# Turning raw x with the roots applied later by GpSimd, and recurrence gates as pairs of 64-row products

## What was changed

x is no longer scaled before it is turned. Raw x is turned, four token tiles to a PSUM bank per 128 channels, the norm's weight is applied as ScalarE and VectorE take the high and low part out, and the token's root is applied to what the projection gives. For the ten channel-major tiles of the first block GpSimd multiplies the stored tile by a row of roots, which goes through DRAM and comes back as a broadcast; for v it is the scale of ScalarE's copy; for the q and k projected ahead VectorE multiplies out of PSUM into a buffer, ScalarE copies the high part and GpSimd subtracts the low part. All loads of x are issued at once, with the first weights in two halves among them.

The gate products of a channel tile become two pairs: each product has 64 rows (one block), and its 128 columns hold both gates of that block. ScalarE's sigmoids become four of 64 partitions in place of two of 128.

The diff, cut to its core:

```diff
-        gate_w = sb("gate_w", [P, CT, 2, P])
-        gate_cur = sb("gate_cur", [P, 2, P])
+        gate_w = sb("gate_w", [P, CT, P])
+        gate_cur = sb("gate_cur", [P, P])
...
-            for c in range(2):
-                sp.dma_start(x_sb(c), io["x"][0][c * P:(c + 1) * P, :]).then_inc(x_in[c], 16)
             def load(col, n, c):
 
                 sp.wait_ge(w_free, n)
                 sp.dma_start(w_raw[:, c], w_cols[:, :, bass.ds(col, 2 * P)]).then_inc(w_in[c], 16)
 
-            for i in range(1, TT // 2):
-                for c in range(2):
-
-                    sp.wait_ge(x_in[c], i * 16)
-                    sp.dma_start(x_sb(i * 2 + c), io["x"][0][bass.ds(i * (2 * P) + c * P, P), :]).then_inc(x_in[c], 16)
-                if i == 1:
-                    load(3 * HALF, 1, 0)
+            for n in range(TT):
+                sp.dma_start(x_sb(n), io["x"][0][n * P:(n + 1) * P, :]).then_inc(x_in[n], 16)
+                if n in (0, 3):
+                    c = n // 3
+                    sp.dma_start(w_raw[:, 0, :, c * P:(c + 1) * P],
+                                 w_cols[:, :, 3 * HALF + c * P:3 * HALF + (c + 1) * P]).then_inc([w_first, w_in[0]][c], 16)
+            load(4 * HALF, 2, 1)
...
+            sp.wait_ge(root_ready, 1)
+            sp.dma_start(persist["root_d"].rearrange("(t p) -> p t", p=P), stat[:, 2, :], allow_slow_non_contiguous=True).then_inc(root_out, 16)
+            sp.wait_ge(root_out, 16)
+            sp.dma_start(root_rows, persist["root_d"].partition_broadcast(P)).then_inc(root_in, 16)
...
-                    half = slice(64 * b, 64 * b + 64)
-                    pool.dma_start(gate_w[half, :, g, half],
+                    at = QK * (g if b == 0 else 1 - g)
+                    pool.dma_start(gate_w[QK * b:QK * b + QK, :, at:at + QK],
                                    src[0].rearrange("(t b) i j -> b i t j", b=2)[b]).then_inc(gates_in, 16)
             pool.wait_ge(gates_in, 64)
-            with pool.Fori(0, CT) as t:
+            pool.wait_ge(root_in, 16)
+            for tile in range(10):
+                pool.wait_ge(proj_out, tile + 3)
+                pool.tensor_tensor(home[tile], home[tile], root_rows, ALU.mult).then_inc(rooted, 1)
+                t = tile - 1
+                if not 0 <= t < CT:
+                    continue
 
                 pool.wait_ge(gates_done, t + 1)
-                pool.tensor_copy(gate_cur[:, :, :], gate_w[:, bass.ds(t, 1)].rearrange("p o g j -> p (o g) j")).then_inc(cur_ready, 1)
+                pool.tensor_copy(gate_cur[:, :], gate_w[:, t]).then_inc(cur_ready, 1)
...
-            def square(i, c):
-                act.wait_ge(x_in[c], i * 16 + 16)
-                link(act.activation(junk[c][:, :], x_sb(i * 2 + c), ACT.Square,
-                                    accum_out=stat[:, 0, span(i * 2 + c, 1)]))
-                act.activation(stat[:, 1, span(i * 2 + c, 1)], stat[:, 0, span(i * 2 + c, 1)], ACT.Sqrt,
-                               bias=eps[:, 0:1], scale=1.0 / D).then_inc(root_ready, 1)
-
-            def high(i, c):
-                act.wait_ge(turned, i * 2 + (c + 3))
-                act.activation(hT_hi[:, :, span(i * 2 * P + c * P, P)],
-                               ps_t[c][:, :, :].rearrange("p a (k n) -> p (a k) n", n=P), ACT.Copy).then_inc(hi_out, 1)
+            def square(n):
+                act.wait_ge(x_in[n], 16)
+                link(act.activation(junk[n % 2][:, :], x_sb(n), ACT.Square, accum_out=stat[:, 0, n:n + 1]))
+
+            def high(half, k):
+                act.wait_ge(turned, half * KT + k + 1)
+                act.activation(hT_hi[:, k, half * HALF:(half + 1) * HALF], turn_banks[k % 4], ACT.Copy,
+                               scale=norm_col[:, k:k + 1]).then_inc(hi_out, 1)
...
-                link(act.activation(r_sb[:, :], ps_t[0][:, :, :].rearrange("p a n -> p (a n)"), ACT.Sigmoid,
-                                    bias=chan[:, t + 20:t + 21]))
-                act.activation(i_sb[:, :], ps_t[1][:, :, :].rearrange("p a n -> p (a n)"), ACT.Sigmoid,
-                               bias=chan[:, t + 24:t + 25]).then_inc(gates_read, 1)
+                halves = [slice(0, QK), slice(QK, P)]
+                for b in range(2):
+                    ins = act.activation(r_sb[halves[b], :], ps_t[b][halves[b], :, :].rearrange("p a n -> p (a n)"),
+                                         ACT.Sigmoid, bias=chan[halves[b], t + 20:t + 21])
+                link(ins)
+                for b in range(2):
+                    ins = act.activation(i_sb[halves[b], :], ps_t[b][halves[1 - b], :, :].rearrange("p a n -> p (a n)"),
+                                         ACT.Sigmoid, bias=chan[halves[b], t + 24:t + 25])
+                ins.then_inc(gates_read, 1)
...
+            square(0)
+            act.wait_ge(w_first, 16)
+            act.activation(w_hi[:, 0], w_raw[:, 0, :, 0:P], ACT.Copy).then_inc(w_hi_ready, 1)
+            square(1)
+            square(2)
+            act.wait_ge(norm_ready, 1)
+            for half in range(2):
+                for k in range(KT):
+                    if half == 0 and k == 4:
+                        act.wait_ge(w_in[0], 16)
+                        act.activation(w_hi[:, 1], w_raw[:, 0, :, P:2 * P], ACT.Copy).then_inc(w_hi_ready, 1)
+                    high(half, k)
+                if half == 0:
+                    for n in range(3, 6):
+                        square(n)
+            for n in range(6, TT):
+                square(n)
+            link(act.activation(stat[:, 1, :], stat[:, 0, :], ACT.Sqrt, bias=eps[:, 0:1], scale=1.0 / D))
+            act.sem_inc(squares_done, 1)
...
-            def scale(i, c):
-                dve.wait_ge(root_ready, i * 2 + (c + 1))
-                link(dve.reciprocal(stat[:, 2, span(i * 2 + c, 1)], stat[:, 1, span(i * 2 + c, 1)]))
-
-                dve.wait_ge(turned, i * 2 + (c + 1))
-                dve.scalar_tensor_tensor(out=xn_sb[c][:, :], in0=x_sb(i * 2 + c),
-                                         scalar=stat[:, 2, span(i * 2 + c, 1)],
-                                         in1=norm_w[:, :], op0=ALU.mult, op1=ALU.mult).then_inc(xn_ready, 1)
-
-            def low(i, c):
-                dve.wait_ge(hi_out, i * 2 + (c + 1))
-                at = span(i * 2 * P + c * P, P)
-                dve.tensor_tensor(hT_lo[:, :, at], ps_t[c][:, :, :].rearrange("p a (k n) -> p (a k) n", n=P),
-                                  hT_hi[:, :, at].bitcast(F32), ALU.subtract).then_inc(lo_out, 1)
-
...
+            dve.wait_ge(norm_turned, 1)
+            dve.tensor_copy(norm_col[:, :], turn_banks[3][:, 0:KT]).then_inc(norm_ready, 1)
+            dve.wait_ge(norm_ready, 1)
+            split_low(1, 0)
+            for half in range(2):
+                for k in range(KT):
+                    if half == 0 and k == 4:
+                        split_low(2, 1)
+                    low(half, k)
+            dve.wait_ge(squares_done, 1)
+            dve.reciprocal(stat[:, 2, :], stat[:, 1, :]).then_inc(root_ready, 1)
...
-            def turn(i, c):
-                pe.wait_ge(xn_ready, i * 2 + (c + 1))
-
-                pe.wait_ge(lo_out, i * 2 + (c + 1))
-                for k in range(KT):
-                    last = pe.transpose(ps_t[c][:, k // 4, (k % 4) * P:(k % 4 + 1) * P],
-                                        xn_sb[c][:, k * P:(k + 1) * P], ident[:, :])
+            def turn(half, k):
+
+                pe.wait_ge(lo_out, half * KT + k + 1)
+                for n in range(4):
+                    if k == 0:
+                        pe.wait_ge(x_in[half * 4 + n], 16)
+                    last = pe.transpose(turn_banks[k % 4][:, n * P:(n + 1) * P],
+                                        x_sb(half * 4 + n)[:, k * P:(k + 1) * P], ident[:, :])
                 last.then_inc(turned, 1)
 
             def part(n, c, h, ks):
                 for k in ks:
+                    pe.wait_ge(lo_out, 4 + h * KT + k + 1)
                     last = split_products(pe, [ps[c % 2][:, h, :]], w_hi[:, c % 2, k, :], w_lo[:, c % 2, k, :],
                                           [hT_hi[:, k, h * HALF:(h + 1) * HALF]],
                                           [hT_lo[:, k, h * HALF:(h + 1) * HALF]], k == 0, k == KT - 1)
                 return last
 
-            for n in range(TT):
-                turn(n // 2, n % 2)
-                if n > 3:
-
-                    pe.wait_ge(lo_out, TT // 2 + 2)
-                    pe.wait_ge(w_lo_ready, n // 2 - 1)
-                    part(n // 2 - 1, n // 2 - 2, 0, range(4 * (n % 2), 4 * (n % 2) + 4))
-            pe.wait_ge(lo_out, TT + 2)
+            pe.wait_ge(norm_in, 16)
+            pe.transpose(turn_banks[3][:, 0:KT], norm_rows, ident[0:KT, 0:KT]).then_inc(norm_turned, 1)
+            pe.wait_ge(norm_ready, 1)
+            for k in range(4):
+                turn(0, k)
+            pe.wait_ge(w_lo_ready, 1)
+            for k in range(KT):
+                part(1, 0, 0, [k])
```

(125 more changed lines are left out.)

12 lines of the change are left out of this document (5 added, 7 removed).

## The computation

```python
def rms_norm(x, w, eps=NORM_EPS):
    xf = x.astype(jnp.float32)
    y = xf * lax.rsqrt(jnp.mean(xf * xf, axis=-1, keepdims=True) + eps)
    return (y * w.astype(jnp.float32)).astype(x.dtype)

# recurrent branch, xc = causal conv of width 4 over xr, plus conv_b
    xb = xc.reshape(b, s, N_RNN_BLOCKS, RNN_BLOCK)
    r = jax.nn.sigmoid((jnp.einsum('bsni,nij->bsnj', xb, w_r).reshape(b, s, c) + b_r).astype(jnp.float32))
    i = jax.nn.sigmoid((jnp.einsum('bsni,nij->bsnj', xb, w_i).reshape(b, s, c) + b_i).astype(jnp.float32))
...
# the layer
        hn = rms_norm(x, mix_norm_w[l])
        proj = hn @ w_in[l]
        q, k, v, xr, gr = jnp.split(proj, splits, axis=-1)
...
        x = x + jnp.concatenate([att, rnn], axis=-1) @ w_out[l]
        hn = rms_norm(x, ffn_norm_w[l])
        x = x + hier_moe(hn, w_router_group[l], b_router_group[l], w_router_expert[l],
                         b_router_expert[l], w_exp_gate[l], w_exp_up[l], w_exp_down[l])
    return rms_norm(x, final_norm_w)
```

## The kernel as it stood

| what | value |
|---|---|
| time, median of 3 runs | 1110.12 us (1107.87 to 1110.39) |
| profiled execution, its own time | 1109.41 us |
| its span | 1107.7 us |
| PE busy | 1058.1 us (96%) |
| DVE busy | 854.5 us (77%) |
| ACT busy | 730.8 us (66%) |
| POOL busy | 137.1 us (12%) |
| PE busy in 0 to 10, 10 to 20, 20 to 30 us | 0.95, 6.58, 6.72 us |
| PE busy in 30 to 200 us | all of it |

### Its profile

The page is one execution under the profiler, slowest core; times in us unless marked ns, Lnnn a source line. Parts: engine busy times, 40 slices in busy tenths (PEclk is TensorE's granted clock), DMA queues, the critical chain, the costliest instruction groups (busy, mean ns, idle before and its releaser), DMA issues.

```text
span 1107.7 us, 15658 instructions
## 1 busy us (share of the span) xinstructions
PE 1058.1 (96%) x5257; PEld 863.7 (78%) x5257; DVE 854.5 (77%) x1212; ACT 730.8 (66%) x988; POOL 137.1 (12%) x158
## 2 busy tenths in 40 slices
PE   4999999999998799999999999999999999999994
PEld 3877777777786688878888888888888888888871
DVE  6375564136657777668999999999999999999996
ACT  6355573246558622236788888888888887888863
POOL 1000010000000100002251111212111121211010
PEclk9999999999999899999999999999999999999997
DMA  7111200000012643477989999999999999999797
GB/s 258 41 39 53 69 12 12 27 20 20 22 53 102 231 151 138 153 266 319 395 335 423 395 391 381 378 392 373 386 379 392 379 384 381 382 387 376 292 376 309
DMA packets 62955, 273.35 MB, mean 247 GB/s; under 512 B 13152, under 2 KB 27648, under 8 KB 42432
## 3 DMA queue, kind: packets, MB, share of 16 engines
q1 hardware_dynamic: 53424, 255.20, 60.0%
q0 software_dynamic: 9344, 17.06, 4.2%
q10 hardware_dynamic: 144, 0.52, 0.1%
HBM read 255.97 MB, written 33.55 MB: 261 GB/s over the span
## 4 chain that ended last, share of the span: by engine, by line
PE 61%; DVE 4%; DMA 1%; ACT 1%; issue 0%; SPq 0%; DVEq 0%; POOLq 0%; ACTq 0%
PE ps_moe L69 18%; PE ps_moe L71 18%; PE ps_moe L73 18%; PE ps_moe L1527 2%; PE ps_moe L1572 1%; PE ps_moe L1310 1%; DVE w_lo L1492 1%; DVE wout_lo L1094 1%; DVE qkvT L2034 1%; PE ps_moe L1300 1%; PE ps_moe L2014 0%; DMA y_second<-y_d 0%; DMA y_d<-y_sb,entries 0%; PE ps_moe L1323 0%; PE ps_moe L1293 0%
## 5 line engine op out<-in xcount | busy, mean ns | idle before, releaser
L1492 DVE TENSOR_TENSOR w_lo<-qkvT,w_hi 128x1024 fp32r<-128x1024 f32 x192 | 223.9, 1225 | 3.0 <-ACT w_hi L1488 0.6
L1488 ACT ACTIVATE w_hi<-qkvT 128x1024 fp32r<-128x1024 f32 x192 | 192.5, 1056 | 13.3 <-PE ps_moe L73 13.3
L69 PE MATMUL ps_moe<-w_hi,x_hi 128*128 128x512 f32 x520 | 163.6, 396 | 1.2 <-DVE x_lo L1545 1.1
L71 PE MATMUL ps_moe<-w_lo,x_hi 128*128 128x512 f32 x520 | 160.9, 391 | 0.0
L73 PE MATMUL ps_moe<-w_hi,x_lo 128*128 128x512 f32 x520 | 160.4, 390 | 0.0
L1492 DVE TENSOR_TENSOR w_lo<-gate_up,w_hi 128x1024 fp32r<-128x1024 f32 x128 | 148.2, 1226 | 2.1 <-ACT w_hi L1488 0.4
L1488 ACT ACTIVATE w_hi<-gate_up 128x1024 fp32r<-128x1024 f32 x128 | 126.5, 1056 | 4.9 <-PE ps_moe L73 4.9
L73 PEld LDWEIGHTS ps_moe<-w_hi,x_lo 128*128 128x128 f32 x520 | 97.6, 188 | 21.1
L71 PEld LDWEIGHTS ps_moe<-w_lo,x_hi 128*128 128x128 f32 x520 | 97.6, 188 | 21.0
L69 PEld LDWEIGHTS ps_moe<-w_hi,x_hi 128*128 128x128 f32 x520 | 95.1, 188 | 19.5 <-DVE x_lo L1545 1.3
L69 PE MATMUL ps_moe<-w_hi,h_hi 128*128 128x512 f32 x248 | 79.5, 401 | 0.0
(11 more groups left out here) (288 smaller groups left out, 1989.2 us busy)
## 6 DMA issues: line engine op xcount, KB each, us to landing
qkvT<-in_w_exp_gate SPq DMA_DIRECT2D x32, 1024.0 KB, 8.7
qkvT<-in_w_exp_up SPq DMA_DIRECT2D x32, 1024.0 KB, 16.0
gate_up<-in_w_exp_gate SPq DMA_DIRECT2D x32, 1024.0 KB, 8.9
gate_up<-in_w_exp_up SPq DMA_DIRECT2D x32, 1024.0 KB, 15.8
qkvT<-in_w_exp_down SPq DMA_DIRECT2D x16, 2048.0 KB, 15.9
down<-in_w_exp_down SPq DMA_DIRECT2D x16, 2048.0 KB, 15.7
hn_d<-qkvT SPq DMA_DIRECT2D x16, 512.0 KB, 3.7
w_raw<-in_w_in SPq DMA_DIRECT2D x6, 1024.0 KB, 5.8
```

What stands on the lines that cost most here:

```text
L69: nc_mm(o, lh, rh[h], start=start, stop=False)
L71: nc_mm(o, lh, rl[h], start=False, stop=False)
L1488: act.activation(two(w_hi, r), raw_unit(u, par), ACT.Copy).then_inc(q.split_high, 1)
L1492: dve.tensor_tensor(two(w_lo, r), raw_unit(u, par), two(w_hi, r).bitcast(F32), ALU.subtract).then_inc(q.split_low, 1)
```

## Forecast, written ahead of the run

TensorE, busy without a gap from 30 to 200 us, was taken to bound the stretch changed; 1110 - 8 (start) - 5 (gates) + 1 (new waits) left about 1097 to 1098 us; forecast 1097, range 1090 to 1105.

## Timing with the edit

The kernel needs nearly the same time, 0.4% more.

The changed kernel takes 1114.39 us (median; 1113.95 to 1115.21) against 1110.12 us: the ratio is 1.004, 95% interval 1.0031 to 1.005, so it is slower by 3 to 6 us. The profiled execution took 1115.21 us, its span is 1113.5 us.

What follows compares the result with a forecast made beforehand.

Steps and rivals of the forecast that it cites:

- The start: First projection: turning raw x lets it start 10 to 12 us earlier; about 3 us come back as later transposes; net 7 to 9.
- The gates: Gate products on TensorE: 32 records cost 14.4 us; fully overlapping pairs would save half, 7 us; 5 taken.
- 1 us for new waits: Term of the sum for the whole kernel: waits newly caused by the change add 1 us.
- off TensorE's path: Ten GpSimd multiplications (38 us spread over a hundred), four more sigmoids' worth of ScalarE time and attention's moved low parts don't delay TensorE.
- the forecast's price: Ten GpSimd multiplications of 128x1024: each at twice the 1.9 us of a single-input one, 38 us in all.
- The named way to a slower time: Four convolutions each some 6 us behind TensorE through roots' DRAM trip and slow GpSimd: about 1121 us; slower by over 0.3%: 0.07.

## Afterwards

### Why the prediction was wrong

**The main cause.** The change was forecast to take 13 us off and made the kernel 4 us slower (1110.12 to 1114.39 us). TensorE gained what was forecast and lost more at two places where it takes work in order: 7.2 us ahead of the first gate product, because the roots came back late, and 7.6 us ahead of the second tile of v, behind ScalarE's and VectorE's chain after the last gates. With the roots applied by VectorE out of PSUM and asked for 10 us earlier, both waits are gone and the same two ideas take the kernel from 1110 to 1095.5 us.

**The start, 7 to 9 us forecast: right in sum, partly by luck.** The first gate product could have started at 57.9 us, where it started at 63.8. That is 5.9 us, and 8.2 without the 2.3 us that the third weight tile now waits for VectorE, a wait the forecast did not have. Both parts were off and the errors offset: the fourth tile of x came at 12.8 us (10 to 12 forecast) and the projection started 9.7 us earlier (10 to 12 forecast), but the transposes moved behind the start cost only 1.5 us net (3 forecast), since the kernel before ran its first twelve products 0.43 us apart and the later ones 0.23, the changed kernel only its first few.

**The gates, 5 us forecast: right.** From one gate step to the next it was 25.2 us and is 23.9: 1.3 us four times, 5.2 us. The pairs overlap, though not to the 7 us of a full overlap; the 5 was a choice below that.

**The step that failed: "1 us for new waits".** This term measured about 20 us. Up to the second v tile: -8.2 for the start, -5.2 for the gates, +2.3 at the third weight tile, +7.2 at the first gate, +1.8 for that gate at the lower clock, +7.6 at the second v tile, in sum +5.5; TensorE was there 5.6 us later (164.78 against 159.2 us). Another 1.6 us went at the lower clock behind it, and attention gave 3.2 back, 2.6 of them as the waits for the one PSUM bank of the projection ahead went (1.8 and 0.8 us before, none after). That leaves TensorE 4.0 us late behind attention, and the medians differ by 4.3.

**Why the first wait was missed.** The forecast had the roots back at about 40 us, the convolution needing them at 45. They left only at 38.7 us, since two sums of squares stood behind the second half's copies; the store of 1,024 single numbers took 10.3 us to land and the broadcast of 512 KB another 4.6. How long this store takes was not reckoned with. With the roots' squares and reciprocal moved ahead, and nothing else, the store left at 29.1 us, the wait went and the time fell to 1110.2 us. The wait's length was not the late roots alone: 4.0 of the 7.2 us are the first convolution, 8.8 us beside GpSimd's products and 4.8 without them.

**Why the second wait was missed.** The forecast put the added sigmoids and GpSimd's work "off TensorE's path" without following what stands in order behind the last gates; and it counted four more sigmoids' worth of time, where there are eight (two more per channel tile, 1.12 us each). Between the last gates and the first scores ScalarE and VectorE form one chain: sigmoids, tanh, exp, a product, root, gelu, the last copy, the splits of q and k. The kernel before had 0.8 us to spare against it.

The change makes the chain longer, by 2.2 us as four sigmoids of 64 partitions take twice the time of two of 128, and by a late load of v weights (4.7 us of ScalarE idle) that waits for VectorE; and it makes TensorE arrive earlier, by the 1.3 us that the last gate step itself gained. 2.2 + 4.7 + 1.3 - 0.8 gives 7.4 of the 7.6 us. GpSimd's share is 3.2 of the late load's 4.7: with its multiplications left out ScalarE stood idle for 1.5 us and the wait was 4.4, and the pairs alone in the kernel before, without any root on GpSimd, show the same 1.5 and 4.4. With the gates and sigmoids undone in the changed kernel the same sum gives 3.9 - 0.8 = 3.1 us, and 3.1 were measured.

So a gain ahead of the chain turned into waiting: the pairs alone made the kernel before 1.7 us slower, with a new wait of 4.4 us and 2.5 us lost at the lower clock (granted 0.51) behind it, and gave about 4 us where the chain no longer bound. Moving only the copy moved the wait to the first scores (7.2 for 7.5 us) and left the time at 1110.8; moving the late load out of the chain cut the wait to 2.8 us and the time to 1103.1. The Trainium skill, TensorEngine Tiling (Array Packing), Performance Considerations, PSUM Bottleneck, says that tiling speeds up TensorE and not the emptying of PSUM. The traces agree, and here the emptying got slower: 3.6 to 1.99 us for the products, 2.24 to 4.48 us for the sigmoids that read them.

**GpSimd: the forecast's price was enough, its place was not.** A multiplication took 2.4 to 3.4 us, under the 3.8 allowed for, but each stood between a copy out of PSUM and the operation that wanted it, and VectorE beside it was slow: 2.86 us for an operation of 0.81, 3.24 for one of 1.23. Each of these ended 0.5 to 1.1 us after the GpSimd product beside it, as if it had stood still until then. The Trainium skill, GPSIMD Engine Reference, Specifications, says that GpSimd shares its SBUF interfaces with VectorE, to the cost of two-port modes and of operations with two SBUF inputs. The traces agree for the operation with two SBUF inputs (3.24 us); in which mode the one-input operation ran, no run here shows. The one product out of PSUM that met a GpSimd product kept its 1.22 us. The slowed operations are part of both waits, 4.0 us of the first and 2.0 us of the second. Where the chain has room they cost nothing: with the roots applied by VectorE, ten idle GpSimd products beside it changed the time by less than its interval (1096.3 against 1095.5 us).

**The named way to a slower time** had the right place and the wrong count: the roots' trip and GpSimd held the first convolution alone, by 7 us, not all four by 6. The wait at v was not in it.

**Left open.** The profiles' last scatter by GpSimd took 1.65, 2.0, 2.8 or 5.2 us with the same code, which moves the end by up to 3 us and makes up some 2 us of the difference between the two profiled spans. What sets it was not tried; the two profiles with the old start have 1.65 us and the eleven with the new one 2.0 to 5.2, so a part of it may come with the change. With the roots moved to VectorE several things went at once (GpSimd's products, ScalarE's copies, the order of the chain), so how the 14.7 us from 1110.2 to 1095.5 divide between them is not shown.

### What to carry to other kernels

When an engine that is always busy is to start earlier or do less, find the next place where it takes something in order from another engine, and how many microseconds that chain had to spare; the gain ends there. A small result that has to cross to other partitions through DRAM belongs at the head of the queue of work, and here a multiplication was cheapest where the data were copied out of PSUM anyway.

### What the runs showed of the hardware

A store of 4 KB from 128 partitions as single 4-byte numbers took 10.3 us to land (10.2 to 10.9 in all eleven profiles that have it), more than twice the 4.6 us of a broadcast load of 512 KB. ScalarE took 1.12 us for 64x1024 and 1.12 us for 128x1024. Beside a GpSimd product VectorE's one-input operation went from 0.81 to 2.86 us and a product of two SBUF tiles from 1.23 to 3.24, while the one product of a PSUM and an SBUF tile that met one kept 1.22 us. After standing idle for 4.4, 7.2 and 7.6 us TensorE was granted 0.51, 0.50 and 0.51 of its clock for the next 3 to 5 us, and its first v products came 0.43 us apart in place of 0.23. Pairs of 64-row products in plain f32 brought a gate step from 3.6 to 1.99 us of TensorE's busy time, and 1.3 us from step to step.
